# Decoder step on one core: rope's other halves by copies between partitions, memory rows normalised in the projection, a fourth sequence's pages gathered earlier

### Which function is being tuned?

```python
q, kc, vc, ks, vs, kw, vw, gn, u, v, ga, gb = split(rms_norm(x, g_mix) @ w_in)
# rope of q (8 heads x 64) and of kc, ks, kw (2 heads x 64 each); half = 32
x1, x2 = xf[..., :half], xf[..., half:]
concatenate([x1 * cos - x2 * sin, x2 * cos + x1 * sin], axis=-1)
# memory keys and values of the prompt, 256 rows of 1024
hm = rms_norm(mem, g_mem)
mk, mv = hm @ w_ck, hm @ w_cv
# compressed keys of the 8 sampled sequences, from pages of a pool
rows = cache_cmp_k[l, page_table]        # 8 pages of 128 rows for each sequence
ck = cmp_mlp(rows, w1[0], w2[0])
```

### What does the change do?

Rope no longer uses TensorE: the partner halves come by four copies of 32 partitions for each tile into a double buffer, and VectorE and GpSimd work on whole tiles of 1056 columns. The first two tiles' copies are issued by GpSimd, the others by SyncE, each when its buffer is free; the second weight load of `w_ck` and the tables of the next block stand between or behind them. The memory rows are loaded, squared and scaled on ScalarE between the projection's gelu and its sigmoid tiles; the first 128 columns of `w_ck` (512 KB) are loaded in the projection too. The memory keys run as one stretch behind the transposes. GpSimd gathers the fourth sequence's pages in `rows_and_gmlp`, between row stores.

```diff
-    rot = np.zeros((P, P), np.float32)
...
+    sign = np.where(a % HD < half, -1.0, 1.0).astype(np.float32)
...
-        "c_sin": np.tile(np.sin(ang), (4, 1)).astype(np.float32),
+        "c_sin": sign[:, None] * np.tile(np.sin(ang), (4, 1)).astype(np.float32),
...
 # class Memory, place
+        self.w_first = self.keys[:, 4:8, :].rearrange("p n (a c) -> p (n a) c", a=2)
...
 # project, SyncE
-                st.load(sp, GAB, 2 * KD, columns(GA_COL))
-                st.load_tile(sp, 0, 0, GN, columns(GN_COL)(0, st.raw[:, GN % 2]))
                 sp.wait_ge(x_stored, 16)
                 sp.wait_ge(split, KD * CH)
                 sp.dma_start(mem.rows, i["mem_prompt"][0].rearrange("(m p) c -> p m c", p=P)).then_inc(mem.rows_in, 16)
+                st.load(sp, GAB, 2 * KD, columns(GA_COL))
+                st.load_tile(sp, 0, 0, GN, columns(GN_COL)(0, st.raw[:, GN % 2]))
+                sp.dma_start(mem.w_first, i["w_ck"][0].rearrange("(k p) n -> p k n", p=P)[:, :, 0:P]).then_inc(mem.first_in, 16)
...
 # project, ScalarE (from rope), between gelu and sigmoid
+                act.wait_ge(mem.rows_in, 16)
+                for m in range(2):
+                    if m == 1:
+                        act.wait_ge(mem.squared, 1)
+                    act.activation(mem.keys[:, 0:4, :].rearrange("p k c -> p (k c)"), mem.rows[:, m], ACT.Square,
+                                   accum_out=mem.one[:, 0, m:m + 1]).then_inc(mem.squared, 1)
+                act.wait_ge(mem.squared, 2)
+                act.activation(mem.one[:, 1, :], mem.one[:, 0, :], ACT.Sqrt, bias=eps[:, 0:1], scale=1.0 / D).then_inc(mem.rooted, 1)
+                act.wait_ge(mem.inverted, 1)
+                for m in range(2):
+                    act.mul(mem.rows[:, m], mem.rows[:, m], mem.one[:, 0, m:m + 1]).then_inc(mem.scaled, 1)
...
 # rope
+        def load_other(eng, u, arrived):
+            if u >= 2:
+                eng.wait_ge(done, u - 1)
+            for n in range(4):
+                at = 32 * n + (32 if n % 2 == 0 else -32)
+                eng.dma_start(other[32 * n:32 * n + 32, u % 2], qk[at:at + 32, ROPED[u], :]).then_inc(arrived[u % 2], 16)
...
                 mem.load_weight(sp, i, 0)
+                load_other(sp, 2, later_in)
                 mem.load_weight(sp, i, 1)
+                for u in range(3, len(ROPED)):
+                    load_other(sp, u, later_in)
                 tables.load(sp, i)
...
 # TensorE
-                pe.wait_ge(mem.table_in, 48)
-                for u, (tile, c) in enumerate(units):
-                    if u >= 2:
-                        pe.wait_ge(sin_done, u - 1)
-                    pe.matmul(ps[u % 2][:, 0:C], mem.rot, qk[:, tile, cols(c)], start=True, stop=True).then_inc(rotated, 1)
-                    if u == FIRST - 2:
-                        turn_memory()
-                    if u >= FIRST:
-                        keys(EACH * (u - FIRST), EACH)
+                turn_memory()
+                keys(0, KD * KD)
...
 # GpSimd
+                for u in range(2):
+                    load_other(pool, u, first_in)
+                pool.wait_ge(mem.table_in, 32)
+                for u, tile in enumerate(ROPED):
                     if u >= 2:
                         pool.wait_ge(done, u - 1)
-                    pool.tensor_tensor(t[:, u % 2, 1], qk[:, tile, cols(c)], mem.cos[:, cols(c)], ALU.mult).then_inc(cos_done, 1)
+                    pool.tensor_tensor(by_cos[:, u % 2], qk[:, tile, :], mem.cos, ALU.mult).then_inc(cos_done, 1)
...
 # VectorE
+                    if u < 2:
+                        dve.wait_ge(first_in[u], 64)
+                    else:
+                        dve.wait_ge(later_in[u % 2], 64 * (u // 2))
+                    dve.tensor_tensor(other[:, u % 2], other[:, u % 2], mem.sin, ALU.mult).then_inc(sin_done, 1)
                     dve.wait_ge(sin_done, u + 1)
                     dve.wait_ge(cos_done, u + 1)
-                    dve.tensor_tensor(qk[:, tile, cols(c)], t[:, u % 2, 0], t[:, u % 2, 1], ALU.add).then_inc(done, 1)
+                    dve.tensor_tensor(qk[:, tile, :], other[:, u % 2], by_cos[:, u % 2], ALU.add).then_inc(done, 1)
...
 # rows_and_gmlp, GpSimd, in the loop over t
+                    if t in (5, 6):
+                        pool.wait_ge(cmp_in, 16 * 5)
+                        pool.wait_ge(mem.full, 6)
+                        gather_pages(nc, pool, mybir.EngineType.Pool, i["cache_cmp_k"], table, [key_pages], page_in, 0, 3, t - 5)
...
 # compress, SyncE and GpSimd
-                for b in range(3, NB):
+                for b in range(4, NB):
```

More of the change, by code:

```diff
@@ L84, in consts @@
         "c_cos": np.tile(np.cos(ang), (4, 1)).astype(np.float32),
-        "c_sin": np.tile(np.sin(ang), (4, 1)).astype(np.float32),
-        "c_rot": rot,
+        "c_sin": sign[:, None] * np.tile(np.sin(ang), (4, 1)).astype(np.float32),
         "c_tril": (a[:, None] <= a[None, :]).astype(np.float32),
@@ L526, in build @@
                     mem = Memory(sem)
+                    mem.first_in = sem("mem_w_first")
                     with ExitStack() as first:
                         gr = first.enter_context(nc.sbuf_tensor("gr", [P, T], F32, side="right"))
-                        mem.rot = first.enter_context(nc.sbuf_tensor("rot", [P, P], F32, side="right"))[:]
                         xT = first.enter_context(nc.sbuf_tensor("x_first", [P, KD, T], F32, side="right"))
@@ L547, in build @@
                             tables = RowTables(sem, sb, parts)
-                            rope(nc, i, sem, sb, banks, qk, ident, eps, gains[:, G_MEM], mem, tables, flat(rows_out.kv.rearrange("p s n c -> p s (n c)")))
+                            rope(nc, i, sem, sb, banks, qk, ident, eps, gains[:, G_MEM], mem, tables, rows_out.home[:])
                             rows_and_gmlp(nc, i, o, sem, sb, banks, gr[0:24], qk, uv, vtok, gates, ident, table, w1, pe_in, mem, mk_kept, tables, rows_out, key_pages, page_in)
@@ L611, in project @@
         rms = sb(ctx, "rms", [P, 2, NT + 1])
+        mem.one = sb(ctx, "mem_one", [P, 2, 2])
         xin = flat(uv[:])[:, 0:NT * D].rearrange("p (t d) -> p t d", t=NT)
@@ L658, in _ @@
                 sp.dma_start(mem.rows, i["mem_prompt"][0].rearrange("(m p) c -> p m c", p=P)).then_inc(mem.rows_in, 16)
-                for dst, name in ((mem.cos, "c_cos"), (mem.sin, "c_sin"), (mem.rot, "c_rot")):
+                st.load(sp, GAB, 2 * KD, columns(GA_COL))
+                st.load_tile(sp, 0, 0, GN, columns(GN_COL)(0, st.raw[:, GN % 2]))
+                sp.dma_start(mem.w_first, i["w_ck"][0].rearrange("(k p) n -> p k n", p=P)[:, :, 0:P]).then_inc(mem.first_in, 16)
+                for dst, name in ((mem.cos, "c_cos"), (mem.sin, "c_sin")):
                     sp.dma_start(dst, i[name]).then_inc(mem.table_in, 16)
@@ L830, in _ @@
                 st.take(dve, UV, 8, scaled(uv))
+                dve.wait_ge(mem.rooted, 1)
+                dve.reciprocal(mem.one[:, 0, :], mem.one[:, 1, :]).then_inc(mem.inverted, 1)
                 dve.wait_ge(x_stored, 16)
@@ L845, in rope @@
     with ExitStack() as ctx:
-        t = scratch[:, 0:4 * C].rearrange("p (s x c) -> p s x c", s=2, x=2)
-        one = sb(ctx, "mem_one", [P, 2, 2])
-        ps = banks(ctx, 2)
+        by_cos = scratch[:, 0:2 * T].rearrange("p (s t) -> p s t", s=2)
+        other = sb(ctx, "other", [P, 2, T])
         mem_ps = banks(ctx, 4)
-        rotated, done, sin_done, cos_done = sem("rotated"), sem("roped"), sem("rope_sin"), sem("rope_cos")
-        units = [(tile, c) for tile in ROPED for c in range(CH)]
-        FIRST, EACH = 5, 4
+        first_in, later_in = ([sem(f"rope_{n}{x}") for x in range(2)] for n in ("first", "later"))
+        done, sin_done, cos_done = sem("roped"), sem("rope_sin"), sem("rope_cos")
+        def load_other(eng, u, arrived):
[4 more added lines that the diff above has]
+                eng.dma_start(other[32 * n:32 * n + 32, u % 2], qk[at:at + 32, ROPED[u], :]).then_inc(arrived[u % 2], 16)
         with nc.Block() as block:
@@ L879, in keys @@
                             pe.wait_ge(mem.kept, KD)
-                        if x % (4 * KD) == 0:
+                        if x == 0:
+                            pe.wait_ge(mem.first_in, 16)
+                        elif x in (KD, 4 * KD):
                             pe.wait_ge(mem.w_in[n // 4], 16)
@@ L883, in keys @@
                             pe.wait_ge(mem.key_kept, n - 3)
-                        last = pe.matmul(mem_ps[n % 4][:, 0:NM], mem.w[:, n // 4, k, (n % 4) * P:(n % 4 + 1) * P], mem.normed[:, k, :],
+                        last = pe.matmul(mem_ps[n % 4][:, 0:NM], mem.w_first[:, k, :] if n == 0 else mem.w[:, n // 4, k, (n % 4) * P:(n % 4 + 1) * P], mem.normed[:, k, :],
                                          start=k == 0, stop=k == KD - 1)
@@ L918, in _ @@
             def _(pool):
-                pool.wait_ge(mem.table_in, 48)
-                for u, (tile, c) in enumerate(units):
+                for u in range(2):
```

(11 more changed lines are left out.)

### Where does the old version spend its time?

One profiled execution on the slowest core, in us unless ns is written; L12 is line 12 of the kernel. 1 busy time (PEld: TensorE's weight loads), 2 busy tenths in 40 slices (PEclk: granted clock), 3 DMA queues, 4 the chain that ended last, 5 costly groups with the idle time before them and its releaser, 6 DMA issues. The chain is left out here.

```text
span 2230.9 us, 38781 instructions
## 1 busy us (share of the span) xinstructions
PE 2135.3 (96%) x14118; PEld 1979.6 (89%) x14118; DVE 925.1 (41%) x1986; ACT 551.2 (25%) x1156; POOL 611.4 (27%) x547
## 2 busy tenths in 40 slices
PE   7999999998989999799999998999999999999997
PEld 7999999875855767589999987999999999999997
DVE  4111111256326677454662346563333333333435
ACT  5001111212326656221130232131111111111113
POOL 2233332234315444422112222121212122122121
PEclk9999999998979999899999999999999999999999
DMA  6111222454314000543312422110211112111112
GB/s 197 55 47 47 70 92 93 153 165 141 111 49 146 3 2 1 132 147 104 124 38 76 189 80 91 39 56 29 59 36 57 47 33 62 33 55 45 33 48 101
DMA packets 203751, 172.05 MB, mean 77 GB/s; under 512 B 25595, under 2 KB 183387, under 8 KB 203066
## 3 DMA queue, kind: packets, MB, share of 16 engines
q1 hardware_dynamic: 196762, 152.64, 22.2%
q0 software_dynamic: 4512, 9.35, 1.5%
q10 hardware_dynamic: 2368, 8.67, 1.0%
HBM read 147.09 MB, written 27.39 MB: 78 GB/s over the span
## 5 line engine op out<-in xcount | busy, mean ns | idle before, releaser
L197 PE MATMUL bank<-tail_hi,tail_w_hi 128*128 128x352 f32 x1248 | 403.3, 323 | 4.8 <-DVE tail_lo L412 3.8
L198 PE MATMUL bank<-tail_lo,tail_w_hi 128*128 128x352 f32 x1248 | 400.1, 321 | 0.0
L199 PE MATMUL bank<-tail_hi,tail_w_lo 128*128 128x352 f32 x1248 | 399.8, 320 | 0.0
L158 POOL TENSOR_TENSOR tail_w_lo<-mem_last_slot,tail_w_hi 128x1024 fp32r<-128x1024 f32 (+2 forms) x100 | 184.5, 1845 | 703.7 <-ACT tail_w_hi L146 703.7
L197 PE MATMUL bank<-mix_hi,in_w_hi 128*128 128x352 f32 x840 | 272.1, 324 | 0.0
L198 PE MATMUL bank<-mix_lo,in_w_hi 128*128 128x352 f32 x840 | 269.9, 321 | 0.0
L199 PE MATMUL bank<-mix_hi,in_w_lo 128*128 128x352 f32 x840 | 269.8, 321 | 0.0
L197 PEld LDWEIGHTS bank<-tail_hi,tail_w_hi 128*128 128x128 f32 x1248 | 234.1, 188 | 6.2 <-issue 5.7
L198 PEld LDWEIGHTS bank<-tail_lo,tail_w_hi 128*128 128x128 f32 x1248 | 234.5, 188 | 0.1
L199 PEld LDWEIGHTS bank<-tail_hi,tail_w_lo 128*128 128x128 f32 x1248 | 233.9, 187 | 0.0
L146 ACT CAST tail_w_hi<-mem_last_slot 128x1024 fp32r<-128x1024 f32 (+2 forms) x100 | 82.3, 823 | 524.9 <-PE bank L199 517.6
(11 more groups left out here) (381 smaller groups left out, 3546.3 us busy)
## 6 DMA issues: line engine op xcount, KB each, us to landing
in_raw<-w_in SPq DMA_DIRECT2D x70, 256.0 KB, 3.2
mem_last_slot<-w_gate SPq DMA_DIRECT2D x44, 256.0 KB, 3.2
mem_last_slot<-w_up SPq DMA_DIRECT2D x44, 256.0 KB, 3.2
mem_last_slot<-w_down SPq DMA_DIRECT2D x80, 128.0 KB, 2.2
gate_kept<-x_first ACTq DMA_DIRECT2D x16, 528.0 KB, 2.7
uv<-gate_kept SPq DMA_DIRECT2D x16, 528.0 KB, 4.5
mem_ring<-cache_mem_v SPq DMA_DIRECT2D x8, 1024.0 KB, 10.9
mem_ring<-cache_mem_k SPq DMA_DIRECT2D x7, 1024.0 KB, 7.2
```

The source lines that it names most:

```text
L158: pool.tensor_tensor(lo, raw, hi.bitcast(F32), ALU.subtract).then_inc(self.split, 1)
L197: pe.matmul(out, hi, x_hi, start=k == 0, stop=False)
L198: pe.matmul(out, hi, x_lo, start=False, stop=False)
L199: last = pe.matmul(out, lo, x_hi, start=False, stop=k == len(terms) - 1)
```

### How long did it take before?

| what | value |
|---|---|
| time, median of 3 runs | 2233.69 us |
| profiled execution: its own time, its span | 2232.55 us, 2230.9 us |
| TensorE busy, share of the span | 2135.3 us, 96% |
| VectorE / GpSimd / ScalarE busy | 925.1 / 611.4 / 551.2 us |
| granted TensorE clock, mean | 0.98 |
| rope's sine product and sum, 128x352 on VectorE | 0.52 us; 0.92 us where GpSimd works beside it |
| rope's cosine product, 128x352 on GpSimd | 0.93 us |
| issue to landing: 528 KB from on-chip memory to HBM / from HBM | 2.7 / 4.5 us |
| issue to landing: `mem_w<-w_ck`, 2048 KB, two at once | 11.6 us (median) |
| issue to landing: one 64 KB page into `mem_w` | 2.0 to 2.3 us |

### What did the forecast say?

The rope block was taken as bound by TensorE's order. Rope 11 us, pages 2.2 and clock 1, less 1 returned, summed to about 13 us: from 2233.7 to 2220.5 us, range 2213 to 2229.

### Faster or slower?

About level: a run takes 0.19% less time than it did.

The changed kernel takes 2227.45 us (median of 20 runs, 2221.66 to 2231.87), against 2231.61 us before (20 runs, 2229.03 to 2234.44): a ratio of 0.9981, 95% interval 0.9975 to 0.9987, or 4.2 us. The forecast was 13 us. The runs of the changed kernel spread over 10 us, those of before over 5.

A forecast was written before the change was run, and what follows sets the result against it.

The forecast's parts named there:

- The rope block: From 433.98 to 482.40 us, 48.4 us, bound by TensorE's order; forecast to lose about 11 us, TensorE ending near 471.
- TensorE's own work in the block: Rope block: 3.4 us of transposes, about 1 of evictions and 16 x 1.89 = 30.2 of keys stay, 35 us.
- 3.2 MB take 8 us and land near 444: Rope block: first 2 MB weight load shares DMA engines with 1.1 MB of copies, landing 1.5 us after first tile's use.
- The tiles' chain: Rope block: copies form a second chain, about 8.5 us per pair of tiles, seventh tile done near 469 us.
- the strongest way to a slower kernel: SyncE's queue: copies wait behind the 2 MB load; at 16 us per pair, time 2240 us; slower given 0.05.
- The pages: Compress block: fourth sequence's pages there in time, 2.2 us less wait; 1 to 3 us more if the half clock stays away.
- The 1 or 2 us that the block of rows and gMLP was to return: Block between rope and compress: later value weights and tables may return 1 or 2 us of the gain.
- ScalarE's extra work in the projection: Projection: about 8 us of extra ScalarE work hides in two tiles of banks.

### Why was the prediction wrong?

**What the 4.2 us are.** They come for the larger part from the fourth sequence's pages. Gathering them early, on the kernel before and with nothing else changed, gave 4.2 us (0.9982, interval 0.9973 to 0.9991). On a chip where the whole change gave 6.3 us, putting only this back took 3.9 of them away. Copies in place of rotation products, and the memory rows' work in the projection, gave the other 2.4 us together (1.1 to 4.9 by the interval). The rope block, where 11 us were forecast, got only 4.8 us shorter, 48.4 to 43.6, and about half of that is gone again before the end. The forecast's range, 2213 to 2229 us, holds the measured 2227.45, but not by the mechanism that was forecast: rope was to give most of the gain and gave the smaller part.

**TensorE's own work in the block: right in kind, 3 us too long.** The forecast had 3.4 us of transposes, 1 us of evictions and 30.2 us of keys (the products with `w_ck`), 35 us. With the weight loads left out TensorE was done 31.6 us after the block's start: 1.9 us of transposes, as no rotation product and no low clock fell among them, 1.8 until the first turned rows were there, and 28.1 of keys. In the changed kernel the keys behind the wait took 26.3 us, and the same ones 24.3 with no wait before them, as TensorE's clock was at 0.50 from 445 to 449 us and at 0.66 from there to 453.

**The step that failed: "3.2 MB take 8 us and land near 444".** The rate, 392 GB/s, was read from a stretch of plain loads from HBM (the chip's main memory) and applied to a mix with copies between partitions. In the mix the engines were as full, but moved 265 GB/s; the first load of `w_ck` landed 14.8 us after its issue, at 447.8, and TensorE waited 7.3 us where 1.5 were forecast. Of these 5.8 us more, 3.8 are the later landing, and 2.0 are TensorE's being through with the first weight tile at 440.5 in place of 442.5 us. The block lasted 43.6 us where 37.4 were forecast, so this wait is nearly all of the 6.2 us that it missed. With the copies cut to 8 of 1056 columns the same load landed after 9.4 us, the wait fell to 2.8 us and the kernel took 2221.18 us, 4.5 less.

Where the time of the engines went: the load alone took 5.7 us of all 16 (370 GB/s), GpSimd's copies alone 4.2 us (260 GB/s). Together they took 8.0 and 4.1, so the copies cost the same and the load 2.3 us more. Whether a copy between partitions is slow by its kind, or because 128 of its 384 packets are under 512 B, no run separates. The Trainium skill (DMA: Bandwidth & Descriptors, Where 436 GB/s comes from) puts the ceiling of copies within on-chip memory at 435 GB/s and that of loads from HBM, as one core's share, near 358. The measured order is the other way, 260 GB/s for the copies alone and 370 for the load, and the measurement decides.

**The tiles' chain: the right shape, too short.** The forecast was 8.5 us for a pair of tiles and the seventh tile done near 469, 35 us after the block's start. With the `w_ck` loads left out the pair took 9.2 us and the seventh tile was done at 470.5, 37.5 us after the start. What sets it there is not the transfer but the arithmetic, in which VectorE and GpSimd take turns. GpSimd's product, 2.4 us where little runs beside it, takes 3.42, as it begins beside VectorE's sine product and ends 2.3 us behind it. VectorE's sum, 1.26 us alone, takes 3.42, as it begins beside GpSimd's product and ends 1.1 us behind that. So a tile costs 1.24 and 3.42 us in a row. The old units were less exposed: their sine product took the rotation from the banks that TensorE writes, and needed 0.53 us beside GpSimd's work, where the sum with two inputs from on-chip memory took 0.92. The Trainium skill (SBUF — State Buffer, SBUF: two separate sides) calls the pair of ports that GpSimd and VectorE share "an **exclusive lock**, not a bandwidth split", for a VectorE instruction with two such inputs; the two times of 3.42 us and the ends one behind the other agree.

In the changed kernel VectorE waits another 4.3 us, for the fourth tile's copies, which stood behind the second 2 MB load in SyncE's queue and landed 7.1 us after issue, where those of the third tile, issued before that load, landed after 2.4 (medians). The forecast had named copies waiting behind a weight load as the strongest way to a slower kernel; it came in a milder form. So removing TensorE's wait alone would not have given 7 us: the tiles end at 475.1, TensorE at 474.2, SyncE's issues at 476.2.

**The pages: right, and too small.** A wait of 2.2 us was forecast to go, with 1 us from the clock; 3.9 and 4.2 us were measured. Over the first 30 us of the compress block the granted clock was 0.77 to 0.78 in the three traces without the early gather and 0.83 to 0.94 in the six with it. The Trainium skill (TensorE: Matmul & The Clock Gate, Part 1: The HAM clock gate) describes a clock that is granted by recent activity; that the stretch at 0.50 is longer where TensorE waits for the pages agrees.

**What comes back later: not foreseen.** In the cross-attention stage, which the change doesn't touch, TensorE waits 3.4 to 3.8 us for a load of `cache_mem_v` in all six traces with the new rope, and 2.0 to 2.2 us in all three with the old one; the stage takes 107.4 to 109.3 us in place of 106.2 to 106.4. The clock adds to it: from 64 us after the stage's start, over 50 us, it was 0.93 in the three traces with 108.7 us or more, and 0.97 in the other six. An unread input in the place of the removed one changed nothing (3.4 us), and the cause is open. The 1 or 2 us that the block of rows and gMLP was to return aren't seen in the changed kernel (60.2 and 60.2 us). ScalarE's extra work in the projection cost nothing, as forecast: the rope block starts at 433.1 us, and at 434.0 before.

**The sum.** From the forecast's 13 us go 6.2 in the rope block and 2.3 to 2.8 in the cross-attention stage; about 1 comes on top from the pages, and 1 that wasn't lost to the block of rows. That is an estimate of about 6 us from single traces. The two kernels' medians gave 6.3 us on one chip (4.2 to 8.7 by the interval) and 4.2 over the 20 runs of the first comparison (2.9 to 5.6); what of the difference between the two is chance isn't known.

### What carries over to other kernels?

Work that leaves the busiest engine lands on others; before counting it as gained, write down every chain that then ends the block, here weights, tile round trips and the issuing queue, since taking 48 us to 35 on one engine moved the block only to the next chain, at 38 to 44. Price a transfer in the mix in which it will run: a rate read from a stretch of loads alone (390 GB/s) didn't hold beside copies between partitions (265). A small wait just before a dense stretch can be worth nearly twice its length, where the clock falls behind it: here 2.2 us of wait were worth 3.9 to 4.2.

### What did the runs show of the hardware?

- Copies between partitions are dear in DMA time: 1.08 MB of them took 4.2 us of all 16 DMA engines, alone and beside a 2 MB load, 260 GB/s. The load took 5.7 us without them and 8.0 beside them. Together the engines moved 265 GB/s at a full share, against 390 GB/s for loads alone. The copies landed 3.2 us after issue for 132 KB alone (median), and 8.8 us beside the load.
- Elementwise instructions of 128x1056 fp32 with two inputs from on-chip memory, on GpSimd and on VectorE, take turns where they meet: 3.42 us each, against 2.4 us on GpSimd and 1.26 us on VectorE where they hardly do.
- Single traced executions lay up to 4.9 us from their kernel's median, 4.7 and 2.7 us under it for the changed kernel and 4.9 over it with the pages put back, enough to make 4 us look like 10. The changed kernel's runs spread over 10 us where those of before spread over 5, but on another chip the kernel before spread over 9; what widens them wasn't isolated.
